# Projections on the residual times the norm weight, with the norm's row scale applied as results leave the banks

**Profile.** How to read it: one execution, slowest core, us unless ns; L and a number is a source line. 1 busy time by engine, 2 the same in 40 slices (tenths; PEclk the granted TensorE clock), 3 DMA queues, 4 the chain that set the end, 5 groups by cost and what they waited for, 6 DMA issues and landing times.

```text
span 1784.8 us, 24674 instructions
## 1 busy us (share of the span) xinstructions
PE 1704.6 (96%) x9729; PEld 1356.0 (76%) x9729; DVE 1308.9 (73%) x1210; ACT 1102.1 (62%) x1065; POOL 82.5 (5%) x102
## 2 busy tenths in 40 slices
PE   6999988899998988889999999999999999999997
PEld 6888867799997988766777777777777777777774
DVE  5565565455545886448888888888888888888888
ACT  4444533444445745346777777787777877777775
POOL 1022220000000010010000000000000000000002
PEclk8999999899998988889999999999999999999999
DMA  9578888355463354558999999999999999999982
GB/s 316 188 260 293 286 301 304 101 188 189 136 216 126 126 157 135 209 190 320 369 369 389 366 368 380 365 386 364 359 393 367 365 381 362 389 368 354 390 314 73
DMA packets 165814, 513.71 MB, mean 288 GB/s; under 512 B 5740, under 2 KB 57140, under 8 KB 158452
## 3 DMA queue, kind: packets, MB, share of 16 engines
q1 hardware_dynamic: 146148, 446.85, 67.7%
q0 software_dynamic: 15696, 57.84, 9.3%
q10 hardware_dynamic: 3904, 8.10, 1.3%
HBM read 472.30 MB, written 40.47 MB: 287 GB/s over the span
## 4 chain that ended last, share of the span: by engine, by line
PE 83%; DVE 7%; ACT 2%; issue 2%; DMA 1%; POOL 0%; DVEq 0%; ACTq 0%; POOLq 0%
PE ps L1830 80%; PE ps L2240 1%; ACT ring_low_parts L958 1%; DVE ring L1365 1%; PE ps L1971 1%; DVE ring_low_parts L1314 1%; DVE ring L1573 1%; DMA ring<-in_state_retention 1%; DMA ring<-in_state_hgrn 1%; DVE ring L1542 0%; DVE expert_arena L1768 0%; DVE arena L1559 0%; DVE ring L1541 0%; PE ps L2226 0%; DVE arena L1493 0%
## 5 line engine op out<-in xcount | busy, mean ns | idle before, releaser
L1744 DVE TENSOR_TENSOR ring_low_parts<-ring,expert_weights_high 128x2048 fp32r<-128x2048 f32 x336 | 761.6, 2289 | 133.9 <-ACT expert_weights_high L1188 131.8
L1188 ACT CAST expert_weights_high<-ring 128x2048 fp32r<-128x2048 f32 x336 | 639.5, 1913 | 195.6 <-PE ps L1830 190.5
L1830 PE MATMUL ps<-expert_weights_high,expert_x_parts 128*96 128x512 f32 x1792 | 453.4, 395 | 1.8 <-DVE expert_x_parts L1724 1.8
L1830 PEld LDWEIGHTS ps<-expert_weights_high,expert_x_parts 128*96 128x96 f32 x1792 | 288.6, 162 | 124.2 <-ACT expert_weights_high L1188 2.0
L1314 DVE TENSOR_TENSOR ring_low_parts<-ring,ring_low_parts 128x1024 fp32r<-128x1024 f32 (+2 forms) x180 | 207.4, 1164 | 171.7 <-ACT ring_low_parts L958 170.4
L1830 PE MATMUL ps<-normed_high,ring_low_parts 128*128 128x264 f32 x1344 | 269.3, 292 | 10.8 <-DVE normed_low L1308 9.8
L958 ACT CAST ring_low_parts<-ring 128x1024 fp32r<-128x1024 f32 (+2 forms) x180 | 179.7, 1000 | 152.9 <-PE ps L1830 152.9
L1830 PE MATMUL ps<-ring_low_parts,expert_x_parts 128*96 128x512 f32 x896 | 244.0, 394 | 0.0
L1830 PEld LDWEIGHTS ps<-normed_high,ring_low_parts 128*128 128x128 f32 x1344 | 218.6, 192 | 13.8 <-issue 10.9
L1830 PE MATMUL ps<-expert_weights_high,hide_parts 128*96 128x512 f32 x896 | 226.2, 394 | 0.0
L1830 PEld LDWEIGHTS ps<-ring_low_parts,expert_x_parts 128*96 128x96 f32 x896 | 144.4, 161 | 63.4 <-DVE ring_low_parts L1744 0.4
(11 more groups left out here) (271 smaller groups left out, 1310.2 us busy)
## 6 DMA issues: line engine op xcount, KB each, us to landing
ring<-in_moe_w_gate SPq DMA_DIRECT2D x56, 2048.0 KB, 7.9
ring<-in_moe_w_up SPq DMA_DIRECT2D x56, 2048.0 KB, 8.2
ring<-in_moe_w_down SPq DMA_DIRECT2D x56, 2048.0 KB, 7.6
ring<-in_ret_w_in SPq DMA_DIRECT2D x8, 2048.0 KB, 12.1
ring<-in_state_retention POOLq DMA_DIRECT2D x32, 512.0 KB, 7.9
out_ret_s<-ring POOLq DMA_DIRECT2D x32, 512.0 KB, 5.1
ring<-in_hg_w_in SPq DMA_DIRECT2D x8, 2048.0 KB, 7.9
ring<-in_ffn_w_gate SPq DMA_DIRECT2D x11, 1024.0 KB, 5.5
```

The source lines that it names most:

```text
L1188: A.copy(half_hi(g), half_raw(g)).then_inc(w_hi_ok, 1)
L1744: V.tensor_tensor(half_lo(g), half_raw(g), half_hi(g).bitcast(F32), ALU.subtract)\
L1830: return nc.tensor.matmul(out, lhsT, rhs, start=first, stop=last)
```

**Starting point.**

- median of 3 runs: 1786.62 us (1782.71 to 1786.95)
- the profiled execution's own time: 1786.57 us
- its span: 1784.8 us
- TensorE busy: 1704.6 us (96%)
- VectorE busy: 1308.9 us (73%)
- ScalarE busy: 1102.1 us (62%)
- DMA moved: 513.71 MB, mean 288 GB/s

**Task.**

```python
def rmsnorm(x, g, eps=NORM_EPS):
    y = x * lax.rsqrt(jnp.mean(x * x, axis=-1, keepdims=True) + eps)
    return y * g

# layer 0
h = rmsnorm(x, norm_mix_g[0])
q, k, v, g = split(h @ ret_w_in)          # retention mixer, rotary on q and k
x = x + retention_output
h = rmsnorm(x, norm_ffn_g[0])
x = x + (silu(h @ wg) * (h @ wu)) @ wd    # dense SwiGLU, D_FF = 2816
# layer 1
h = rmsnorm(x, norm_mix_g[1])
q, f, i, g = split(h @ hg_w_in)           # HGRN2 mixer: silu(q), sigmoid(f), silu(g)
x = x + hgrn_output
x = x + moe_swiglu(rmsnorm(x, norm_ffn_g[1]))   # top 2 of 8 experts
y = rmsnorm(x, final_norm_g)
```

**Change tried.** The three norms ahead of projections (the numbers n = 0, 1, 2 in the code) are taken apart. Block k of x is multiplied by the norm weight alone and split at once, k by k, when the residual add of that k is done (at the start: when x is transposed). The projections run on these parts. The squares are summed by TensorE behind the first tile of the projection, and root and reciprocal follow. When a tile leaves its bank, VectorE multiplies it by the reciprocal (for q and k of retention the rotation tables are multiplied by it once instead); Silu and Sigmoid then run on ScalarE from SBUF. In HGRN, two kinds of copies out of the banks (`i_tok` and the sample columns of `oH`) go from VectorE to ScalarE. At the start the first half of the first weight piece has a semaphore of its own, and the transposes of x come in another order. The squares get their own place in the arena, and the parts of the hidden layer, `sg` and `hid` move in memory.

```diff
-            def norm(n):
-
-                kind = ("wo", "fd")[n - 1]
-                if not n:
-                    for j in range(6):
-                        freed(act, ("xt", j))
-                for c in range(4):
-                    if n:
-                        freed(act, (kind, 2 * c + 1))
-                    A.activation(hT[:, 2 * c:2 * c + 2, :], xT[:, 2 * c:2 * c + 2, :], ACT.Square).then_inc(squares, 1)
-                    if c < 3:
-                        gain(n, c)
+            def gain_high(n, hi, k):
+
+                A.activation(hi[:, k, :], xT[:, k, :], ACT.Copy, scale=vec[:, GAIN[n] + k:GAIN[n] + k + 1])\
+                    .then_inc(h_hi_ok, 1)
+
+            def square(n, c):
+
+                A.activation(sq_at[n][:, 2 * c:2 * c + 2, :], xT[:, 2 * c:2 * c + 2, :], ACT.Square).then_inc(squares, 1)
+
+            def root(n):
+
                 filled(act, ("ms", n))
                 frees(A.activation(std[:, :], bank(("ms", n))[:, 0:NT], ACT.Sqrt, bias=eps_n), ("ms", n))
 
-            def gain(n, c):
-
-                for k in (2 * c, 2 * c + 1):
-                    A.activation(h_full[:, k, :], xT[:, k, :], ACT.Copy,
-                                 scale=vec[:, GAIN[n] + k:GAIN[n] + k + 1]).then_inc(x_gain_ok, 1)
-
-            def split_norm(n, hi):
-
-                gain(n, 3)
-                for c in range(4):
-                    act.wait_ge(h_full_ok, 4 * n + c + 1)
-                    A.copy(hi[:, 2 * c:2 * c + 2, :], h_full[:, 2 * c:2 * c + 2, :]).then_inc(h_hi_ok, 1)
-
             def high_part(n):
 
-                act.wait_ge(arrived[where[blocks[n][1]]], need[blocks[n][1]])
+                if blocks[n][1] == ("rwq", 0) and blocks[n][2] == 0:
+                    act.wait_ge(first_arrived, 16)
+                else:
+                    act.wait_ge(arrived[where[blocks[n][1]]], need[blocks[n][1]])
                 if n >= FPL:
                     consumed(act, n - FPL)
                 A.copy(block_hi(n), block_raw(n)).then_inc(fw_hi_ok, 1)
...
-            norm(0)
+            for j in (2, 3):
+                filled(act, ("xt", j))
+                frees(A.copy(xT[:, 4 * (j % 2):4 * (j % 2) + 4, P:2 * P],
+                             bank(("xt", j)).rearrange("p (a t) -> p a t", a=4)), ("xt", j))
+                for i in (0, 4, 5, 2) if j == 2 else (1, 3):
+                    freed(act, ("xt", i))
+                for k in range(4 * (j % 2), 4 * (j % 2) + 4):
+                    gain_high(0, n_hi, k)
             high_part(0)
-            split_norm(0, n_hi)
+            for c in range(4):
+                square(0, c)
             for n in range(1, FPL):
                 high_part(n)
             for t in range(8 * RH + 16):
@@ -975,18 +985,13 @@
                     ahead(("qk", QK_TILES[h][j]))
                 elif h < RH:
                     i = 4 * h + j - 4
-                    filled(act, ("v", i))
-                    if i >= 2:
-                        filled(act, ("vtr", i - 2))
-                    A.copy(tmpT[:, i % 2, 0:NP_], bank(("v", i))[:, 0:NP_])
-                    frees(A.copy(v_smp[:, i, :], bank(("v", i))[:, NP_:NT]), ("v", i))
                     ahead(("v", i))
                 else:
-                    filled(act, ("g", j))
-                    if j == 5:
-                        filled(act, ("st", 3, 1))
-                    frees(A.activation(gT[:, j, :], bank(("g", j))[:, 0:NT], ACT.Silu), ("g", j))
                     ahead(("g", j))
+                    freed(act, ("g", j))
+                    A.activation(gT[:, j, :], gT[:, j, :], ACT.Silu).then_inc(g_silu, 1)
+                if t == 0:
+                    root(0)
...
-            norm(1)
-            split_norm(1, h_hi)
+                freed(act, ("wo", i))
+                gain_high(1, h_hi, i)
+                if i % 2:
+                    square(1, i // 2)
             for n in range(F0, F1):
                 kind, i = blocks[n][0]
+                high_part(n + FPL)
+                if n == F0:
+                    root(1)
                 if kind == "fg":
-                    filled(act, ("fg", i))
-                    if i >= 2:
-                        freed(act, ("fu", i - 2))
-                    frees(A.activation(sg[:, i % 2, :], bank(("fg", i))[:, 0:NT], ACT.Silu), ("fg", i))
-                high_part(n + FPL)
+                    freed(act, ("fg", i))
+                    A.activation(sg[:, i % 2, :], sg[:, i % 2, :], ACT.Silu).then_inc(gs_ok, 1)
                 if kind == "fu":
-                    freed(act, ("fu", i))
+                    act.wait_ge(hid_full, i + 1)
                     A.copy(hid_hi[:, i, :], hid[:, i % 2, :]).then_inc(hid_hi_ok, 1)
-            norm(2)
-            split_norm(2, n_hi)
+                if kind == "fd" and block_closes(n):
+                    freed(act, ("fd", i))
+                    gain_high(2, n_hi, i)
+                    if i % 2:
+                        square(2, i // 2)
             for h in range(HH):
-                filled(act, ("hf", h))
-                frees(A.activation(hf[:, h, :], bank(("hf", h))[:, 0:NT], ACT.Sigmoid), ("hf", h))
                 ahead(("hf", h))
+                if h == 0:
+                    root(2)
+                freed(act, ("hf", h))
+                A.activation(hf[:, h, :], hf[:, h, :], ACT.Sigmoid).then_inc(f_sig, 1)
...
-                filled(act, ("hq", h))
-                frees(A.activation(hq[:, h, :], bank(("hq", h))[:, 0:NT], ACT.Silu), ("hq", h))
                 ahead(("hq", h))
+                freed(act, ("hq", h))
+                A.activation(hq[:, h, :], hq[:, h, :], ACT.Silu).then_inc(q_ok, 1)
...
-                filled(act, (kind, i))
-                if kind == "hi":
-                    if i >= 2:
-                        filled(act, ("ib", 1, i - 2))
-                    frees(A.copy(itmp[:, i % 2, :], bank((kind, i))[:, 0:NT]), (kind, i))
-                else:
-                    frees(A.activation(hgt[:, i, :], bank((kind, i))[:, 0:NT], ACT.Silu if t >= HG_STEP[9] else ACT.Copy),
-                          (kind, i))
+                if 1 <= t <= 9:
+                    filled(act, ("itr", t - 1))
+                    o = bank(("itr", t - 1))
+                    if t <= 8:
+                        d = A.copy(i_tok[:, :, P * t - P:P * t], o[:, 0:256].rearrange("p (a e) -> p a e", a=2))
+                    if t >= 2:
+                        d = A.copy(oH[:, t - 2, NP_:NT], o[:, 256:264])
+                    frees(d, ("itr", t - 1))
                 ahead((kind, i))
+                if t >= HG_STEP[9]:
+                    freed(act, (kind, i))
+                    A.activation(hgt[:, i, :], hgt[:, i, :], ACT.Silu).then_inc(hgate_ok, 1)
...
-            def split_norm(n, hi, lo):
+            def gain_low(n, hi, lo, k):
+
+                dve.wait_ge(h_hi_ok, 8 * n + k + 1)
+                V.scalar_tensor_tensor(out=lo[:, k, :], in0=xT[:, k, :], scalar=vec[:, GAIN[n] + k:GAIN[n] + k + 1],
+                                       in1=hi[:, k, :].bitcast(F32), op0=ALU.mult, op1=ALU.subtract).then_inc(h_ready, 1)
+
+            def row_scale(n):
 
                 freed(dve, ("ms", n))
                 link(V.reciprocal(rstd[:, :], std[:, :]))
-                for c in range(5):
-                    if c < 4:
-                        dve.wait_ge(x_gain_ok, 8 * n + 2 * c + 2)
-                        full = h_full[:, 2 * c:2 * c + 2, :]
-                        V.tensor_tensor(full, full, rstd[:, :].unsqueeze(1).to_broadcast([P, 2, NT]), ALU.mult)\
-                            .then_inc(h_full_ok, 1)
-                    if c:
-                        z = slice(2 * c - 2, 2 * c)
-                        dve.wait_ge(h_hi_ok, 4 * n + c)
-                        V.tensor_tensor(lo[:, z, :], h_full[:, z, :], hi[:, z, :].bitcast(F32), ALU.subtract)\
-                            .then_inc(h_ready, 1)
+
+            def scaled(dst, name):
+
+                filled(dve, name)
+                frees(V.tensor_tensor(dst, bank(name)[:, 0:NT], rstd[:, :], ALU.mult), name)
 
...
+            for c in range(2):
+                for i in ((0, 2, 4, 5), (1, 3))[c]:
+                    freed(dve, ("xt", i))
+                for k in range(4 * c, 4 * c + 4):
+                    gain_low(0, n_hi, n_lo, k)
             for n in range(FPL):
                 low_part(n)
-            dve.wait_ge(s_rot, 16)
...
+                if t == 1:
+                    ahead(("qk", QK_TILES[0][0]))
+                    row_scale(0)
+                    dve.wait_ge(s_rot, 16)
+                    for tab in (cos, sin):
+                        i = V.tensor_tensor(tab, tab, rstd[:, :], ALU.mult)
+                    link(i)
...
-                    ahead(("v", 4 * h + j - 4))
+                    i = 4 * h + j - 4
+                    filled(dve, ("v", i))
+                    if i >= 2:
+                        filled(dve, ("vtr", i - 2))
```

(154 more changed lines are left out.)

10 lines of the change are left out of this document (4 added, 6 removed).

**After the run.** Run time went down by 0.99%.

The changed kernel took 1768.27 us (median of 4, 1766.83 to 1769.23) against 1786.71 us for the kernel before in the same session (median of 4). The ratio is 0.9901, 95% interval 0.9884 to 0.9918: 18.4 us faster, where 20 were forecast.

A forecast was written before the change was run, and what follows sets the result against it. The prediction took most of the 1785 us span as bound by TensorE. Norms -21, start -5 and VectorE losses +6 sum to -20 us, giving 1767 us, range 1757 to 1777.

The forecast's parts named there:

- What is saved ahead of the experts reaches the end: From 760 us on TensorE never waits for the mixers, so time saved ahead of that point reaches the end.
- 21 us from the second and third norm: Stretches from 328.9 and 536.9 us: each norm costs 13.7 us, afterwards about 3 us; gain 10.5 us each.
- 5 us from the start: At the start: first product can move from 24.2 to near 17 us; squares, mean square and DMA leave 5 us gain.
- 4 us lost in HGRN: HGRN stretch, 595 to 709 us: extra VectorE multiplies, only partly paid back by copies moved to ScalarE, lose 4 us.
- 2 us lost in retention: Retention: gate and v leave the banks through VectorE, losing 2 us.
- Gate and up tiles: Dense SwiGLU: VectorE is busy half the time, so its extra 0.43 us multiply for each tile hides.
- The way to a slower kernel: VectorE's queue order makes TensorE wait at 22 gate/up pairs and 24 HGRN tiles, ending near 1792 us; chance of slower 0.02.

**Why the prediction was right, and where its terms were off.**

**The main cause.** The kernel became 18.4 us faster (1786.71 to 1768.27) because TensorE stands still far less at three norms. At the second norm it waited 6.6 us before and waits 1.7 us now, at the third 6.5 and 1.2 us, and the first product of the kernel starts at 15.8 us in place of 24.2. Before, nothing of a norm's work began until the last residual block had been added: squares, mean square, root, reciprocal, multiply and split then followed one another while TensorE waited. Since the projections now run on the residual times the weight alone, that product is split block by block while TensorE still multiplies the last tiles. At the second and third norm this early split matters more than the later reciprocal. With the split started only after the last residual add the kernel took 1775.54 us, 7.1 us more by the ratios; with TensorE made to wait for the reciprocal at these two norms, but the split left early, 1769.85 us, which can't be told from the changed kernel. Together they give back 8.7 of the 17.7 us won there, so what is left is won with either one of them alone. The algebra is still what permits both, since a block that must carry the row scale can't be split before the reciprocal is there.

**What is saved ahead of the experts reaches the end: right.** From the first expert product to the end both kernels take 981.6 us.

**21 us from the second and third norm: right in kind, 3 us too much.** I put 13.7 us of loss on each norm before and 3 us after. For before, I took 77 of the 85 matmuls in 23.1 us for products; 16 of the 85 belong to the mean square, so 69 were. In 23.1 us TensorE ran 69 products before, and 132 and 151 after. At the 1517 products per 184.9 us of an undisturbed stretch these are 8.4, 16.1 and 18.4 us of work, so a norm cost 14.7 us before and costs 7.0 and 4.7 us after; 7.7 and 10.0 us were won. Of these, 4.8 and 5.4 us are waits that went. The other 2.9 and 4.6 us are work that ran slower before. The granted clock was 0.78 over these 23.1 us before and is 0.93 and 1.00 after; at the second norm the mean square took 5.88 us before and 4.61 us after. The mis-sized term is the mean square, which I put, with the last block's add, gain and subtraction, at 3 us. It is in full float32: its 8 matmuls leave 16 records and take 3.72 us at full clock, 0.465 us for each of the 8 against 0.122 us for a product. True float32 makes four passes through the array, by the Trainium skill (FP8 and Floating Point Precision, section TensorE Precision Notes); the ratio of 3.8 measured here agrees. At the second norm the lower clock comes on top: two kernels with the same program there had it at 1.00 throughout and ran 145 products in the 23.1 us, which makes the norm cost 5.4 us and not 7.0.

**5 us from the start: about right.** The first product came at 15.8 us instead of 24.2, near the forecast 17. ScalarE's first copy of a 128x512 bank, a mark behind the first tiles, stands at 68.1 us in the kernel before, at 62.0 in the changed kernel, and at 62.5 to 64.5 in five others that start as it does, so the start won 3.6 to 6.1 us. Part of that spread is the clock: 0.92 between 40 and 62 us in the three that come at 64.4 to 64.5, 1.00 in the others. With mean square, root and reciprocal put back ahead of the first product this mark came at 67.5 us, and the kernel took 1772.04 us, 3.8 us more by the medians, which is not clear of noise.

**4 us lost in HGRN: the size was near, the place wrong.** I put the loss in the stretch of the 16 i and gate tiles, with the eight q tiles beside it. In the 92 us from the first state store on nothing was lost: the copies that went to ScalarE pay for the new multiplies, and VectorE is busy 69.4 us there against 69.3. The loss is all ahead of the first exponential, where the q tiles got a multiply of 0.43 us each and no copy left VectorE: 26.84 us became 32.41, and VectorE's busy time grew by just as much, 5.58 us: nine such multiplies are 3.8 us of it and one more weight low part 1.2 us. With the q tiles' multiply left out, the stretch took 28.32 us and the kernel 1763.70 us. With eight idle multiplies in its place it took 31.58 us, so most of the cost is VectorE's time and not the waits between engines. In these four kernels the stretch is VectorE's busy time plus 5.1 to 5.5 us. The 1.5 us by which the stretch without the q multiplies still lies above the kernel before were not tried by themselves.

What stands ahead in a queue has to be done first: with the low part of the last block of x put ahead of two weight low parts (2.35 us) in VectorE's program, TensorE's wait at the second norm fell from 1.73 to 0.49 us. The Trainium skill (PSUM — Partial Sum Buffer, section Engine vs sequencer instructions) says that the queues of ScalarE and VectorE are strictly first in, first out. The trace agrees, by that fall of 1.24 us.

**2 us lost in retention: not found.** From that first copy to the first square of retention's group norm the kernel before took 189.0 us, and the seven kernels with the multiplies at retention's banks 187.6 to 189.4, the changed one 187.9. So neither a loss of 2 us nor a gain is shown.

**Gate and up tiles: right.** The second multiply per pair hid. TensorE was busy all 114.0 us from 344.4 us on, with VectorE at 78.4 us. The way to a slower kernel, with waits at each pair and at each HGRN tile, did not come about. Its sum was also off: 22 waits of 0.6 us, 24 of 1 us and 2 us in retention, less the 26 us of gain, end near 1800 us and not 1792.

The sum of -20 came out near the measured -18.4 partly by luck, because errors of both signs met in it: 3 us too much gain at the norms and 1.6 us too little loss at the q tiles against a loss of 2 us in retention that is not found and a start that won 6 us, and not 5, in the profiled run.

**What to carry to other kernels.**

When a norm or another reduction stands ahead of a matmul, ask first which of its work needs only one block, and put that work under the last tiles of the stage before; here awaiting the root and the reciprocal made a standstill of 2.5 us a norm with the split done early, in place of 1.7 and 1.2 us, and the split done late cost the kernel 7.1 us over two norms. A factor moved to the results is paid once for every output tile: compare the number of tiles with the slack of the engine that takes them from the banks, stretch by stretch. It was free where VectorE was busy 78 of 114 us and cost its full time where VectorE was busy 22 of 27.

**What the runs showed that I had not expected.**

The half-speed clock did not follow from the program. With the same instructions and the same wait of 1.73 us at the second norm, TensorE's granted clock was 0.72 between 326 and 332 us in the changed kernel and in one other, and 1.00 in two more; from the last product ahead of the norm to the SwiGLU's down projection it took 137.2 us in the first two and 135.5 us in the others. The same happened at the start, where six kernels with one program, but for one semaphore increment, reached ScalarE's first copy of a 128x512 bank at 62.0 to 62.5 us with the clock at 1.00 between 40 and 62 us, or at 64.4 to 64.5 us with it at 0.92. The Trainium skill (TensorE: Matmul & The Clock Gate, section What's actually happening) says of the half-speed matmuls at a kernel's start that their number varies from run to run of the same kernel. These profiles show the like further on, behind a wait in mid-kernel. A difference of 2 to 3 us between single profiles is therefore no evidence on a wait: shortening that wait to 0.49 us left the median at 1768.97 us.

The wait may still matter. Over the 23.1 us from the last product ahead of the second or third norm, the clock was 1.00 in all six cases where TensorE waited 0.5 or 1.2 us, below 1.00 in two of four where it waited 1.7 us, and below 1.00 in all four where it waited 2.5 to 3.3 us. What decides was not tried.
